# Rows of b turned one item later in the recurrence's first unit

**Trace summary.** How to read it: one execution, slowest core, us unless ns; L and a number is a source line. 1 busy time by engine, 2 the same in 40 slices (tenths; PEclk the granted TensorE clock), 3 DMA queues, 4 the chain that set the end, 5 groups by cost and what they waited for, 6 DMA issues and landing times.

```text
span 3322.1 us, 46336 instructions
## 1 busy us (share of the span) xinstructions
PE 3163.7 (95%) x18494; PEld 2406.5 (72%) x18494; DVE 1974.0 (59%) x3362; ACT 1424.6 (43%) x2611; POOL 0.2 (0%) x4
## 2 busy tenths in 40 slices
PE   8988999999999998999999999899999999999878
PEld 7446666688888877778888666677745887787766
DVE  3635667657666666775554633577644576656575
ACT  2213555654333344553233532466521554444333
POOL 0000000000000000000000000000000000000000
PEclk9999999999999999999999855799999999999999
DMA  7510000042233255633333300000034334455545
GB/s 268 190 45 1 1 1 1 32 133 83 86 109 111 92 191 204 205 110 114 105 108 114 124 12 5 21 22 28 3 130 152 128 105 144 142 193 199 181 155 184
DMA packets 254519, 351.33 MB, mean 106 GB/s; under 512 B 12384, under 2 KB 142048, under 8 KB 251104
## 3 DMA queue, kind: packets, MB, share of 16 engines
q1 hardware_dynamic: 254304, 348.37, 31.3%
HBM read 263.91 MB, written 84.41 MB: 105 GB/s over the span
## 4 chain that ended last, share of the span: by engine, by line
PE 74%; DVE 11%; DMA 9%; issue 4%; ACT 2%; SPq 0%; DVEq 0%; ACTq 0%
PE ps L199 71%; DMA wr<-in_w_down 6%; DVE wl L407 3%; DMA hid<-ob 2%; PE ps L1573 1%; DVE NM L2430 1%; PE ps L935 1%; ACT wh L383 1%; DVE MM L3191 1%; DVE ob L1326 0%; DVE Yf L508 0%; PE ps L2875 0%; DMA wr<-hid 0%; DVE QT L2449 0%; DVE RT L2448 0%
## 5 line engine op out<-in xcount | busy, mean ns | idle before, releaser
L199 PE MATMUL ps<-ffn_h,wh 128*128 128x512 f32 x2176 | 672.8, 390 | 11.2 <-DVE ob L1326 8.0
L407 DVE TENSOR_TENSOR wl<-wr,wh 128x512 fp32r<-128x512 f32 x610 | 403.0, 687 | 279.4 <-ACT wh L383 276.8
L383 ACT ACTIVATE wh<-wr 128x512 fp32r<-128x512 f32 x610 | 364.1, 625 | 468.7 <-PE ps L199 270.0
L199 PEld LDWEIGHTS ps<-ffn_h,wh 128*128 128x128 f32 x2176 | 408.1, 188 | 100.4 <-DVE ob L1326 12.2
L199 PE MATMUL ps<-ffn_h,wl 128*128 128x512 f32 x1088 | 423.9, 390 | 0.0
L199 PE MATMUL ps<-in_h,wh 128*128 128x512 f32 x1200 | 370.9, 390 | 4.5 <-DVE Yf L837 4.5
L199 PE MATMUL ps<-wh,wh 128*128 128x512 f32 x756 | 302.7, 400 | 46.5 <-DVE wl L407 46.5
L199 PE MATMUL ps<-wl,wh 128*128 128x512 f32 x756 | 299.8, 397 | 0.0
L199 PE MATMUL ps<-wh,wl 128*128 128x512 f32 x756 | 299.7, 396 | 0.0
L199 PEld LDWEIGHTS ps<-in_h,wh 128*128 128x128 f32 x1200 | 225.7, 188 | 52.1 <-DVE Yf L837 4.9
L199 PEld LDWEIGHTS ps<-ffn_h,wl 128*128 128x128 f32 x1088 | 204.5, 188 | 42.9
(11 more groups left out here) (371 smaller groups left out, 5228.9 us busy)
## 6 DMA issues: line engine op xcount, KB each, us to landing
hid<-ob SPq DMA_DIRECT2D x174, 256.0 KB, 2.3
wr<-hid SPq DMA_DIRECT2D x84, 512.0 KB, 4.5
wr<-in_w_down SPq DMA_DIRECT2D x72, 512.0 KB, 3.7
wr<-in_w_up SPq DMA_DIRECT2D x54, 512.0 KB, 4.6
wr<-in_w_in SPq DMA_DIRECT2D x42, 512.0 KB, 5.1
kept<-ob SPq DMA_DIRECT2D x84, 256.0 KB, 2.0
late<-in_w_ada SPq DMA_DIRECT2D x16, 1024.0 KB, 7.4
wr<-in_w_out SPq DMA_DIRECT2D x32, 512.0 KB, 4.3
```

The source lines that it names most:

```text
L199: return e.op.matmul(out, left, right, start=start, stop=stop, skip_group_check=True)
L383: e.op.activation(self.rows(s)[0], src, ACT.Copy).then_inc(*e.event(self.name + "_act", ("w_high", self.name, s)))
L407: e.op.tensor_tensor(lo, src, hi.bitcast(F32), ALU.subtract).then_inc(*e.event(self.name + "_dve", ("w_low", self.name, s), *done))
```

**Old kernel.**

| what | value |
| --- | --- |
| median of three timed executions | 3341.72 us |
| the profiled execution's own time | 3323.86 us |
| its span in the profile | 3322.1 us |
| TensorE matmuls busy | 3163.7 us (95%) |
| VectorE busy | 1974.0 us (59%) |
| ScalarE busy | 1424.6 us (43%) |
| mean granted TensorE clock | 0.954 |
| share of TensorE in the chain that ended last | 74% |
| from 2080 to 2090 us: TensorE busy, granted clock | 10.00 us of 10.00, 0.50 |
| from 2120 to 2160 us: TensorE busy, granted clock | 32.37 us of 40.00, 1.00 |

**Task.**

```python
def chunk_band_attention(q, k, v, rel_bias):
    ...
    scores = jnp.einsum('bnqhd,bnkhd->bnhqk', qc, kb).astype(jnp.float32) * (d ** -0.5)
    ...
    scores = jnp.where(valid[None, :, None, None, :], scores + bias[None, None], NEG_INF)
    p = jax.nn.softmax(scores, axis=-1)
    out = jnp.einsum('bnhqk,bnkhd->bnqhd', p.astype(vb.dtype), vb)

def rwkv7_time_mix(p, ...):
    ...
    def step(state, inp):
        r_t, w_t, k_t, v_t, aa_t, bb_t = inp
        sa = jnp.einsum('bhij,bhj->bhi', state, aa_t)
        state = (state * w_t[:, :, None, :] + sa[..., None] * bb_t[:, :, None, :]
                 + v_t[..., None] * k_t[:, :, None, :])
        y = jnp.einsum('bhij,bhj->bhi', state, r_t)
        return state, y
```

**Modification.** In unit 0 alone, TensorE turns the rows of b, and all that follows them, one step later (one item of the attention), and ScalarE likewise copies them one step later. The steps of VectorE stay, and so do the arithmetic and the order of each engine's preparation.

```diff
@@ enter_tensor
         self.rows_tensor(e, j, "a_rows", lambda i: self.AR[:, 0, c + 2 * i:c + 2 * i + 2, :].rearrange("p a n -> p (a n)"), ("at", j))
         yield
+        if j == 0:
+            yield
         self.rows_tensor(e, j, "b_rows", lambda i: a_[:, i * 128:(i + 1) * 128], ("b_end", j))
         yield
         yield
```

**Forecast.** TensorE was taken to set the pace of the second attention, its 1.87 us wait dropping the clock. Five heads at 13.2 us each gave 66 us, 3341.72 to about 3276 us; likeliest 3278 us, range 3255 to 3342 us.

**After the run.** Change in run time: -3.2%.

The changed kernel takes 3231.49 us (median of four executions) where the kernel before takes 3337.44 us (median of four): a ratio of 0.9683 with a 95% interval of 0.9639 to 0.9727, about 106 us less. One of the four executions of the changed kernel took 3349.12 us at a mean granted clock of 0.944 and is left out of the ratio; the other three took 3227.42 to 3232.00 us at 0.982 or 0.983.

What follows compares the result with a forecast made beforehand.

Steps and rivals of the forecast that it cites:

- the likeliest case: Second attention, behind item 22's wait: the clock holds for most of the five heads, giving 3278 us.
- the forecast sum of 3276 us: Five heads behind the wait, 13.2 us saved on each at the full clock: 66 us off 3341.72 us.
- The two things that were to spoil it: Clock not back after 1860 to 1880 us, time near 3338 us; or a later head change drops it, only part of 66 us.
- The slower outcome: Clock misses its return ahead of item 22 more often, the head behind costs 13 us more: about 3355 us; chance 0.05.

Runs made afterwards that it cites:

- the pause one head later: The changed kernel, with ScalarE copying k's rows out again in item 30 and TensorE waiting for that copy: 3308.5 us, ratio 0.9953 to the kernel before.

**Why the prediction was right in its cause and wrong in its size.**

**The cause held.** The prediction said that TensorE stood still for 1.87 us in item 22 of the attention, waiting for ScalarE to empty the PSUM bank into which b's rows were to be turned. It took as the likeliest case that this wait dropped the clock for the five heads behind it. The main cause of the measured 106 us is just that. In the kernel before, the clock fell inside the wait, which lasted from 1916.12 to 1917.99 us (columns: us; busy us of PE, PEld, DVE, ACT, POOL with counts; granted clock; DMA share; GB/s):

```profile
1916.00:1917.00 1.00, 0.12 (x1) 0.00 (x0) 0.97 (x3) 1.00 (x4) 0.00 (x0) 1.00 0.69 261
1917.00:1918.00 1.00, 0.01 (x1) 0.01 (x1) 0.18 (x2) 0.94 (x4) 0.00 (x0) 0.53 0.02 5
```

With the wait alone put into the changed kernel, the clock was 0.52 right behind it, and the kernel took 3325.4 us, as before the change (ratio 1.0001). With the wait alone taken out of the kernel before, by giving b's rows a bank of their own in their old place, it took 3226.67 us. The direct cost of the wait is 2 us; the rest is the five heads at the full clock.

**The size of a head at the full clock was wrong, and this is the step that failed.** The sum took 23.5 us for a head at the full clock, from the head that ended at 1915.90 us, against 36.7 us at half: 13.2 us a head, 66 us in all. At the full clock the five heads take 20.7 us for the first and 19.9 us for the second. The head that was used as the measure also carried work of the preparation of the recurrence's first unit on TensorE itself. That head in the kernel before, and then the second of the five heads in the changed kernel, same columns:

```profile
1892.40:1915.90 23.50, 22.98 (x131) 15.68 (x131) 21.50 (x49) 15.41 (x36) 0.00 (x0) 1.00 0.05 15
```

```profile
1936.73:1956.59 19.86, 19.86 (x117) 13.82 (x117) 13.33 (x33) 10.19 (x29) 0.00 (x0) 1.00 0.06 17
```

The first has 14 more matmuls, all of them the preparation's, and they take some 2.55 us of TensorE's time, counted from their starts to the start of the matmul behind them. TensorE also stood still in it for 0.52 us, of which 0.36 us in two waits for VectorE, on which the preparation weighs most (busy 21.50 of 23.50 us, against 13.33 of 19.86 us). So most of the 3.6 us between the two heads is TensorE's own preparation work, which the later heads do not have. The first of the five heads had also cost 40.35 us before, not 36.7: the wait and the turning of b's and k's rows lie in it. With the measured sizes, the stretch from the first item of head 3 to the attention's last quotient went from 194.8 to 105.4 us: 89.4 us, in place of the predicted 66.

**The starting point was too high.** The 66 us were taken off the median of the three timed executions, 3341.72 us. The profiled execution, from which the rows came, took 3323.86 us; 89.4 us off that gives 3234.5 us, and the profiled execution of the changed kernel took 3232.00 us. The executions of the kernel before spread from 3315.66 to 3350.90 us, and the two medians lie 106 us apart where the two traces lie 92 us apart. In 26 further executions of the kernel before the time goes with the clock: the 12 above 3333 us had a mean granted clock of 0.944 to 0.950, the others 0.951 to 0.956. That would follow if the clock failed to come back by 1900 us in the longer ones; no trace of the kernel before shows it. Of the 44.5 us between the forecast sum of 3276 us and the measured time, the heads account for 23 us and the starting point for 18 us. The measured time lies 24 us below the lower end of the range, 3255 us.

**The two things that were to spoil it.** One was that the clock, which also falls near 1860 us, does not come back in some executions, so that the wait has nothing left to lose. This does happen: a trace of the kernel with only TensorE's half of the change was at 0.50 from 1860 us on and took 3349.33 us, and one of the four executions of the changed kernel took 3349.12 us at a mean clock of 0.944. It was the exception in the changed kernel, one execution of four, so the time of 3338 us that this would have meant did not come as the median. The other, that a later change of head would drop the clock anyway, did not happen: from 1916 to 2016 us it was 1.00.

**The slower outcome.** The prediction's way to a slower time, that the moved rows would spoil the clock's return ahead of item 22, fits no trace of the change: the return comes before 1890 us, ahead of every moved instruction. Whether the share of executions without the return differs between the kernels was not settled by so few executions: one of four with the change, three of eight with TensorE's half alone, none of four with b's rows in a bank of their own.

**What to carry to other kernels.**

When a stage runs at half the TensorE clock, look at what TensorE did just before the clock fell: here one wait of 1.87 us for a PSUM bank, 0.06% of the span, cost some 90 us, though TensorE has waits of up to 7.5 us elsewhere. A bank of its own for one group of turns, or one more item between the copy and the next turn, was enough. A wait that stands ahead of a fall is only a suspect; putting it back alone and taking it away alone showed that this one was the cause. And a rate that is to be carried from one stretch to another has to come from a stretch with the same work in it, on TensorE itself and on the engines that it waits for.

**What the runs showed of the hardware.**

A single standstill of 1.86 to 1.87 us was followed by a clock of 0.50 in all three traces where TensorE came to it at 1.00 or close to it: the kernel before, the wait put back, and the pause one head later. Behind it the clock did not return in the attention, though the profile shows TensorE busy without a break, in the kernel before for almost 190 us:

```profile
1916.00:2108.00 192.00, 189.68 (x613) 129.84 (x612) 67.88 (x166) 58.06 (x149) 0.00 (x0) 0.50 0.02 7
```

With no such standstill the same heads ran 100 us at 1.00, and there TensorE did 587 matmuls, about as many as the 613 in the row above. So this stage ran at either level for as long as it lasted, and where TensorE came to item 22 at the full clock, one short wait decided which.

Neither half of this is a rule for the whole kernel. A standstill of that length does not always drop the clock: near 1240 us, ahead of the attention, TensorE stood still for 1.93 us in the kernel before and for 2.40 us in the changed one, and the clock stayed at 1.00. The clock can also fall without one: in the trace of the changed kernel it was 0.81 from 1850 to 1860 us and 0.50 behind, where TensorE was busy 9.60 of those 10 us and no standstill was above 0.33 us. And a fall can be short: in the kernel before, where a standstill of 2.38 us ended at 746.72 us, the clock was 0.57 from 746 to 750 us and 1.00 from 750 to 760 us. What cost the time in the attention is that the clock stayed down.

The Trainium skill, "TensorE: Matmul & The Clock Gate", section "A second HAM failure mode: psum-queue depth-cycling", tells of a kernel in which short idles of TensorE, while it cycled through PSUM banks, let the clock swing between its two levels. The traces here agree that in this stage a wait of 1.87 us for a bank was enough to lose the clock, but show it lost once and for the rest of the stage, 0.50 throughout, not swinging.

What drops the clock near 1860 us in all seven traces, and what brings it back near 1883 us in six of them and not in the seventh, stays open.
